# Hybrid encoder layer: local queries multiplied between the second and third key piece, attention fillers moved up one unit, exponential table loaded behind the keys

## The edit

The four pieces of the local queries (sq) are multiplied behind the second key piece, ahead of the third. Their rotation on GpSimd has a step of its own behind the last key read. Every filler group of units 1 to 10 moves up by one unit, and the gates' groups behind unit 10 too. ScalarE executes one small exponential behind the keys. The pieces are numbered anew: before fk is 8 to 11, skv 12 and 13, sq 14 to 17; after fk is 8, 9, 14, 15, sq 10 to 13, skv 16 and 17.

```diff
     def build(self):
-        names = [...] + [("fk", b) for b in range(4)]
-        names += [("skv", i) for i in range(2)] + [("sq", i) for i in range(4)]
+        names = [...] + [("fk", b) for b in range(2)]
+        names += [("sq", i) for i in range(4)] + [("fk", b) for b in range(2, 4)] + [("skv", i) for i in range(2)]
...
             self.refill(w, lag=0)
+            if b == 1:
+                for piece in self.pieces_of("own", "sq", 4, lambda g, w: [("q_keep", "sq", g, w)]):
+                    self.put(piece, lag=0)
             if b in (1, 2):
                 for t in range(2):
                     self.add(("mem_norm", "mem_scale")[b - 1], t)
         self.add("x_read")
+        self.add("sq_rope")
...
-        sq = self.pieces_of("own", "sq", 4, lambda g, w: [("q_keep", "sq", g, w)])
...
-        for u, pieces in enumerate([sq, *memk, memv[0] + memv[1], memv[2], memv[3], mq, gates[0]]):
-            if u == 8:
+        for u, pieces in enumerate([*memk, memv[0] + memv[1], memv[2], memv[3], mq, gates[0], gates[1]]):
+            if u == 7:
                 self.add("gate_room")
             self.slot(u, pieces)
-        self.slot(10, gates[1])
+        self.slot(10, gates[2])
         self.add("sigmoid", 0)
-        self.put_all(gates[2][:2])
         self.add("sigmoid", 1)
+        self.put_all(gates[3][:2])
+        self.add("sigmoid", 2)
         self.outputs(9)
         self.unit_turns(10)
-        self.put_all(gates[2][2:] + gates[3][:1])
+        self.put_all(gates[3][2:] + gates[4][:1])
         self.add("out_split", 1)
-        self.put(gates[3][1])
-        self.add("sigmoid", 2)
-        self.put_all(gates[3][2:])
+        self.put(gates[4][1])
+        self.add("sigmoid", 3)
+        self.put_all(gates[4][2:])
         self.outputs(10)
         self.add("attention_read")
-        self.put_all(gates[4][:2])
-        self.add("sigmoid", 3)
-        self.put_all(gates[4][2:] + gates[5][:1])
+        self.put_all(gates[5][:1])
         self.add("sigmoid", 4)
...
             elif kind == "x_read":          # ScalarE
                 act.wait_ge(k_done, 8)
+                act.wait_ge(half_set, 1)
+                act.activation(inv[:, 0, 0:1], minus_half[:], ACT.Exp)
...
-            elif kind == "q_keep" and a[0] == "sq":          # GpSimd
-
-                pool.wait_ge(*freed(a[1]))
+            elif kind == "sq_rope":
+                pool.wait_ge(*freed(plan.group_of["sq"][0]))
                 q = q_nat[:].rearrange("p (h d) -> p h d", h=HEADS)
```

More of the change, by code:

```diff
@@ L141, in build @@
     def build(self):
-        names = [("fv", i) for i in range(4)] + [("fq", i) for i in range(4)] + [("fk", b) for b in range(4)]
-        names += [("skv", i) for i in range(2)] + [("sq", i) for i in range(4)]
+        names = [("fv", i) for i in range(4)] + [("fq", i) for i in range(4)] + [("fk", b) for b in range(2)]
+        names += [("sq", i) for i in range(4)] + [("fk", b) for b in range(2, 4)] + [("skv", i) for i in range(2)]
         names += [("memk", h) for h in range(4)] + [("memv", i) for i in range(4)]
```

## The program it belongs to

```
h = rmsnorm(x, g_mix_pre);  z = h @ w_in            # x is 1024 x 1024
fq, fk, fv, flog, sq, sk, sv, mq, glog = split(z)    # 512,512,512,8,512,128,128,512,3072
y_fox = fox_attention(fq, fk, fv, log_sigmoid(flog + b)) @ w_o_fox      # 8 heads x 64, causal
y_swa = swa_sink_attention(rope(sq), rope(sk), sv, sinks) @ w_o_swa     # 8 query, 2 key heads, local window
y_mem = memory_cross_attention(mq, rmsnorm(mem), w_mem_kv) @ w_o_mem    # 4 heads x 128, 256 tokens
merged = sum_i sigmoid(glog_i + b_i) * y_i
x = x + rmsnorm(merged @ w_out, g_mix_post)
a, c = split(rmsnorm(x, g_ffn_pre) @ w_ffn_in)
x = x + rmsnorm((silu(a) * c) @ w_ffn_out, g_ffn_post)
```

## Baseline

| what | value |
|---|---|
| time, median of 3 runs | 385.09 us (384.83 to 385.22) |
| the profiled execution's own time | 384.63 us |
| its span (first to last instruction, slowest core, core 5) | 382.8 us |
| spans of the 8 cores | 380.2 to 382.8 us |
| busy: PE, DVE, ACT, POOL | 361.6, 300.5, 255.6, 60.8 us |
| 88 to 125 us (key stage and window keys): PE, DVE, ACT busy | 36.22, 24.91, 19.75 of 37 us |
| 125 to 145 us (units 0 to 2): PE, DVE, ACT busy | 16.28, 16.50, 16.66 of 20 us |
| 145 to 190 us: PE, DVE busy | 45.00, 35.08 of 45 us |
| 230 to 320 us: share of the time that the DMA engines were busy | 1.00 |
| table load ahead of the first exponential of unit 0 | starts at 129.95, 1.28 us |
| first exponential of unit 0 | starts at 131.87, idle before it 0.64 us behind the negated maximum (DVE) |

### Profiler output for the unedited kernel

The page is one execution under the profiler, slowest core; times in us unless marked ns, Lnnn a source line. Parts: engine busy times, 40 slices in busy tenths (PEclk is TensorE's granted clock), DMA queues, the critical chain, the costliest instruction groups (busy, mean ns, idle before and its releaser), DMA issues.

```text
span 382.8 us, 4878 instructions; the slowest of 8 cores (380.2 to 382.8 us)
## 1 busy us (share of the span) xinstructions
PE 361.6 (94%) x1738; PEld 293.4 (77%) x1738; DVE 300.5 (78%) x349; ACT 255.6 (67%) x365; POOL 60.8 (16%) x60
## 2 busy tenths in 40 slices
PE   7799999999999879999999999998989999999993
PEld 7588878888888678988777777866777888888872
DVE  4745623845786977877799999999989998899893
ACT  3557623745545987867767897574779767777771
POOL 1557500000050440000233008000220000000001
PEclk9899999999999999999999999999999999999998
DMA  7999710740341486544859999999999999999601
GB/s 188 310 333 329 265 58 0 243 143 0 110 155 65 121 280 214 211 164 166 279 190 286 230 334 343 329 344 330 324 331 332 341 326 316 341 343 338 222 1 55
DMA packets 25544, 88.91 MB, mean 232 GB/s; under 512 B 3240, under 2 KB 3496, under 8 KB 25512
## 3 DMA queue, kind: packets, MB, share of 16 engines
q1 hardware_dynamic: 24368, 84.93, 68.2%
q10 hardware_dynamic: 1152, 3.67, 3.2%
HBM read 88.06 MB, written 0.52 MB: 231 GB/s over the span
## 4 chain that ended last, share of the span: by engine, by line
PE 55%; DVE 26%; ACT 7%; issue 7%; DMA 4%; POOL 0%; SPq 0%; DVEq 0%; POOLq 0%; ACTq 0%
DVE w_lo L987 12%; PE acc L1448 8%; PE acc L1454 8%; PE acc L1451 7%; PE acc L1502 4%; PE acc L1496 4%; PE acc L1499 4%; PE wide L1431 3%; PE wide L1430 3%; PE wide L1436 3%; PE turn_ps L1546 3%; DVE fk L1062 2%; ACT fk L846 2%; DMA x_in<-in_x_blocks 2%; ACT w_hi L768 2%
## 5 line engine op out<-in xcount | busy, mean ns | idle before, releaser
L987 DVE TENSOR_TENSOR w_lo<-raw,w_hi 128x1024 fp32r<-128x1024 f32 x54 | 68.3, 1282 | 12.8 <-ACT w_hi L768 12.4
L987 DVE TENSOR_TENSOR w_lo<-raw_keys,w_hi 128x1024 fp32r<-128x1024 f32 x49 | 63.4, 1318 | 4.2 <-ACT w_hi L768 3.5
L768 ACT ACTIVATE w_hi<-raw 128x1024 fp32r<-128x1024 f32 x56 | 57.6, 1055 | 4.4 <-DMA raw<-in_weights 4.3
L768 ACT ACTIVATE w_hi<-raw_keys 128x1024 fp32r<-128x1024 f32 x50 | 51.5, 1057 | 0.6 <-PE acc L1454 0.6
L987 DVE TENSOR_TENSOR w_lo<-raw_heads,w_hi 128x1024 fp32r<-128x1024 f32 x24 | 28.2, 1218 | 1.3 <-ACT w_hi L768 1.1
L1448 PE MATMUL acc<-w_hi,hT_hi 128*128 128x512 f32 x88 | 28.7, 407 | 0.0
L1454 PE MATMUL acc<-w_lo,hT_hi 128*128 128x512 f32 x88 | 27.7, 396 | 0.0
L1451 PE MATMUL acc<-w_hi,hT_lo 128*128 128x512 f32 x84 | 26.5, 396 | 0.0
L399 PE MATMUL acc<-xg,w_hi 128*128 128x512 f32 x64 | 25.6, 399 | 0.0
L401 PE MATMUL acc<-xg,w_lo 128*128 128x512 f32 x64 | 25.2, 394 | 0.0
L400 PE MATMUL acc<-xg,w_hi 128*128 128x512 f32 x64 | 25.1, 392 | 0.0
(11 more groups left out here) (240 smaller groups left out, 863.9 us busy)
## 6 DMA issues: line engine op xcount, KB each, us to landing
raw<-in_weights SPq DMA_DIRECT2D x56, 512.0 KB, 8.7
raw_keys<-in_weights SPq DMA_DIRECT2D x50, 512.0 KB, 17.4
raw_heads<-in_weights SPq DMA_DIRECT2D x24, 512.0 KB, 17.5
raw_tail<-in_weights SPq DMA_DIRECT2D x10, 512.0 KB, 17.0
raw<-in_x_rows SPq DMA_DIRECT2D x8, 512.0 KB, 13.1
x_in<-in_x_blocks SPq DMA_DIRECT2D x5, 512.0 KB, 14.4
x_in<-in_x_blocks SPq DMA_DIRECT2D x6, 256.0 KB, 9.5
gates<-in_b_branch ACTq DMA_DIRECT2D x3, 512.0 KB, 7.6
```

The source lines that it names most:

```text
L768: act.activation(out, in_, ACT.Copy).then_inc(signal, 1)
L987: dve.tensor_tensor(out, whole, f32(high), ALU.subtract).then_inc(signal, 1)
```

## A guess before measuring

The prediction took TensorE to bound the kernel, with 4.5 us of idle time to win back in units 0 to 2. Its terms, 5.9 - 1.2 - 0.7 + 2.35 - 1.6 = +4.7 us, gave 389.8 us, range 386.3 to 392.5.

## On the chip

New time over old: 1.0279, so slower.

The changed kernel takes 395.88 us (median of 4 runs, 395.42 to 395.91); beside it the kernel before takes 385.15 us. The ratio is 1.0279, with a 95% interval of 1.0259 to 1.0299: 10.7 us slower, where 4.7 us slower was forecast. One of the four runs of the kernel before took 396.11 us, in a slower state of the chip that the ratio leaves out; the other three took 384.83 to 385.22 us.

What follows compares the result with a forecast made beforehand.

Steps and rivals of the forecast that it cites:

- The wait itself: Key stage: TensorE waits 107.5 - 101.6 = 5.9 us for the split of the third key piece.
- The clock, the step that failed first: Key stage: the wait was counted as 5.9 us of idle time, with no term for a slower clock.
- The end of the keys and units 0 to 2: Idle before first scores (1.19 us) and 0.72 us go; unit 0 0.35 to 2.7 us, unit 1 2.24 to 0.6.
- The late units, the second step that failed: Stages behind unit 2: they keep TensorE nearly full; the sum has no term for them.
- The table load: Ahead of the first exponential: the load (1.28 us) did not hold it, so moving it gains nothing.
- The rival in the forecast: Key stage: third key piece split in time, wait under 1 us, removed lag wins 2 us, 383.5 us; faster 0.10.

## Afterwards

### Why the prediction was wrong

The direction and the main mechanism, the wait for the third key piece, were right; two terms were left out: 4.7 us slower was forecast, 10.7 us was measured. The main cause of the measured outcome is TensorE's wait for the split of the third key piece, 5.9 to 6.5 us on the eight cores, and the halved clock behind it, about 2.2 us more; against it stands only the wait that the change takes away at the end of the keys, 1.2 us on the slowest core and 0 to 1.2 us on the others. By the medians over the cores the key stretch lost 7.6 us, attention units 0 to 7 lost 0.7 and the stretch behind unit 7 lost 2.6.

- **The wait itself.** The forecast was that the third key piece, now five numbers behind the second, would find its split buffer freed only by the second, and its split queued behind the reading of that piece: 5.9 us. The trace shows 6.4 us on the slowest core. With the split alone put ahead of that reading, the wait was 2.4 to 2.6 us and the key stretch 4.1 us shorter, and nothing of it came back later. This step held.
- **The clock, the step that failed first.** The forecast priced the wait as idle time only, with the matmuls behind it at full speed ("TensorE waits 107.5 - 101.6 = 5.9 us"). On the slowest core the granted clock was at 1.00 before the wait, at 0.50 (1.2 GHz) from 104 us on, and still at 0.50 in the stretch from 112 to 114 us, up to six microseconds into the next piece; matmuls started 0.43 us apart in place of 0.23. With empty matmuls (of ones, their result read by nobody) issued in the wait the clock stayed at 1.00 and the key stretch went from 49.45 to 47.26 us: 2.2 us. The Trainium skill (TensorE: Matmul & The Clock Gate, "Part 1: The HAM clock gate") describes just this, a clock that is halved by idleness and released by sustained work; this trace agrees. The sum should have had this term.
- **The end of the keys and units 0 to 2.** Forecast: 1.2 us won ahead of the first scores, 2.7 us of waits in unit 0, 0.6 in unit 1, and the 0.7 us wait for the local keys gone. Measured on the slowest core: the 1.2 us were won (on four of the eight cores there were only 0 to 0.4 us to win); unit 0 has 1.4 + 1.0 = 2.4 us, unit 1 has 0.3, and the wait for the local keys grew from 0.7 to 1.2. In sum units 0 to 7 lost 0.7 us where 0.05 was forecast.
- **The late units, the second step that failed.** The forecast took the stages behind unit 2 as unchanged ("the later stages keep TensorE nearly full"). They lost 2.6 us. One memory-value piece, 2.8 us of TensorE's work, moved out of the stretch behind unit 7, and the stretch became only 0.2 us shorter. VectorE was busy there for 78.4 of 82.8 us before and for 76.7 of 82.2 after; that it bounds the stretch, so that TensorE's moved work saved nothing, is read from these busy times and not shown by a run. The three weight pieces that GpSimd splits kept their numbers and so fell one unit earlier, too; with them moved along, 0.8 of the 2.6 us came back in the trace, though the times did not show it.
- **The table load.** Forecast: moving it gains nothing. With the load put back, units 0 to 7 took 0.7 us longer. A small miss, in the change's favour: with the late load the granted clock fell to 0.50 behind a wait of 2.0 us on six of the eight cores, with the early load it did not fall there.
- **The rival in the forecast** (the split is in time after all, 383.5 us) did not happen on any core.

Why none of the places tried for the local queries paid: with three of the four pieces behind the second key piece and one between the halves of the third, TensorE waited only 0.4 us for the split of the third key piece, yet the stretches behind the first key copy were 300.5 us, 6.5 us above the kernel before. With the split put ahead of the reading they were 300.3 us. With all four behind the window keys they were 302.2 us, 8.2 us above: five low parts stood ahead of unit 0's maximum, and TensorE waited 4.5 us for the exponential. Before the change the local queries were the filler under which VectorE and ScalarE worked off their backlog and did unit 0's softmax; TensorE's free time there was 4.5 us in all, and each other order tried cost more than it could win. What makes up the 1.8 us of the late loss that GpSimd's pieces do not explain is read from the busy times alone; no run isolated it.

### What to carry to other kernels

A piece that moves forward in a stream with a ring of split buffers takes its neighbours' buffers with it: count which use frees each buffer, and look at when the engine that makes the split really gets there, not at when TensorE is done. Price a new wait of TensorE with the clock behind it: here a wait of 5.9 to 6.5 us cost about 2.2 us more. Filler matmuls that hide a softmax are not free to go because other work follows; check what the other engines still owe at that point. Taking TensorE's work out of a stretch need not shorten it: here 2.8 us less made a stretch 0.2 us shorter in which TensorE was busy for 97% of the time and VectorE for 95%.

### What the runs showed of the hardware

- The same wait had two outcomes. After 2.4 to 2.6 us of idle time the granted clock fell to 0.50 on six cores and stayed at 1.00 on two; the difference in the key stretch was 1.5 us. After 5.9 to 6.5 us it fell on every core, and the key stretch was 1.3 to 2.9 us longer than in the run with the clock kept up. In the kernel before, at the wait of 1.8 to 2.2 us ahead of unit 2's scores, it fell to 0.50 on four of the eight cores and stayed at 1.00 on the other four. Empty 128x128 matmuls, 24 of them in 5.4 us, held it at 1.00 on all eight.
- GpSimd and VectorE slow each other when both subtract a 128x1024 split. The rows are from core 0 of the run in which the pieces that GpSimd splits were moved:

```profile
206.97 1.22 DVE L991 TENSOR_TENSOR w_lo<-raw,w_hi 128x1024 fp32r<-128x1024 f32 x1
```

```profile
207.09 3.32 POOL L1286 TENSOR_TENSOR w_lo<-raw_keys,w_hi 128x1024 fp32r<-128x1024 f32 x1 [5.21 <-ACT w_hi L770]
```

```profile
208.76 2.73 DVE L991 TENSOR_TENSOR w_lo<-raw_keys,w_hi 128x1024 fp32r<-128x1024 f32 x1
```

  The split that VectorE began ahead of GpSimd's took 1.22 us, as one alone does; the one that it began in the middle of GpSimd's took 2.73 us and ended 1.1 us behind it. GpSimd's took 3.32 us; one beside a reduction and other short work of VectorE took 2.39. In the changed kernel a pair of fk subtractions took 2.99 us in place of 1.39 while GpSimd scaled the memory rows. The Trainium skill (GPSIMD Engine Reference, "1. Specifications") has the two engines share their SBUF interfaces, with contention where a VectorE instruction has two SBUF inputs; these rows agree. So what GpSimd takes over is not all won: here VectorE was spared one split of 1.2 us, and its next one took 1.5 us longer.
